# Prompt attention in a hybrid decoder layer: probabilities stationary, or values stationary with two branches side by side

## The chip, the cores and the metric

The kernel runs on one core of one Trainium2 chip. The metric is the time of one execution on the device in microseconds; the time before is the median of three runs.

## The reference, cut to what matters

One layer of a decoder trunk with three parallel branches (HGRN2, S5 and NSA attention), a gated merge and a SwiGLU. The change touches only NSA attention over the prompt: 1024 tokens, 8 heads of 64, two groups of keys and values. Every query attends three times, and gates weigh the three outputs:

```python
o_cmp, p_cmp = attend_dense(q, k_cmp, v_cmp, dist_c, dist_c >= 0, rel_bias)   # 63 compressed blocks
o_sel = sel_attend(q, qpos, idx, kb, vb, rel_bias)      # with 1024 tokens every block is selected: causal
o_win = win_attend_prompt(q, k_win, v_win, rel_bias)    # the last 512 tokens
# each: s = q k^T + bias(distance); p = softmax(s); o = p v
o_c = g[..., 0] * o_cmp + g[..., 1] * o_sel + g[..., 2] * o_win
```

## The kernel before

`build_program` runs stages one after the other on the core, a barrier between them: projections, HGRN, compression, attention of the sample tokens, prompt attention (`prompt_attention_stage`, L1706), S5's gate, trunk. Each stage writes out by hand what every engine does in order, with semaphores between engines.

Prompt attention loops over 8 heads, and in a head over 8 tiles of 128 queries (i, or n counted over all heads). At a head's start TensorE flips the strip of position biases (L1872, L1874), and VectorE copies it to SBUF as `table` (L2011). Then, for tile i:

- `scores` (L1813 to L1826, TensorE): queries (128x128) stationary, keys moving, into PSUM banks 0 to 3. The selected branch has (i + 1) x 128 columns, the window min(i + 1, 5) x 128, the compressed blocks 64.
- `bias_and_max` (VectorE, L1953 adds a bias and takes the row maximum): first the selected scores, then, from L1970 on, the window's and the compressed ones. The negated maxima release `sel_neg` and `win_neg`.
- ScalarE's exponentials with row sums (L1926, L1928, L1929). They release `exp_done`.
- `values`: TensorE transposes the probabilities in pieces of 128x128 (L1845), four in one PSUM bank, banks 4 to 6 in turn; ScalarE copies each chunk of four to `p_sel` or `p_win` (`copy_probs`, L1912) and releases `pt_copied`; TensorE multiplies. The probabilities are stationary and 64 columns of values move: L1857 selected, L1861 window, L1863 compressed, into three 64 column parts of bank 7. Before the pieces of a chunk it waits for that chunk's copy.
- `finish` (VectorE, L1992 to L2005): reciprocal of the sums times the gates, then three operations that scale and add the three parts into `out`; `tile_set` lets the store follow.

The products are plain fp32, and the profile shows each as two records, the transposes as one. The engines run staggered, TensorE in this order:

```python
for i in range(NT):
    scores(h, i)
    if h or i:
        values(*divmod(h * NT + i - 1, NT))
```

ScalarE copies tile n - 1 before it takes the exponentials of tile n; VectorE biases tile n before it finishes tile n - 1. The next `scores` waits for `win_neg` of the tile before, since scores have one set of banks.

The sample attention (L1263) has products with probabilities stationary in 64 columns and values moving in 128: L1531 does one half of the array after the other, L1558 takes the halves in turn.

Of the kernel before, what the change touches and what calls it, by code (L numbers as in the profile page):

```python
# [1705 lines left out]
def prompt_attention_stage(nc, heads_t, qkv, tok, strips, kt_cmp, v_cmp, flip_in, ident_in, out_rows):  # L1706
# [7 lines left out]
    with ExitStack() as ctx:  # L1714
# [24 lines left out]
        cols = sb("cols", [P, 2, 24])  # L1739
# [3 lines left out]
             ("const_in gate_exp gates_set strip_used flip_mm table_set sel_mm win_mm sel_neg win_neg exp_done pt_tr pt_copied o_mm o_read tile_set passed anyc k_zero k_hi k_split q_hi q_split").split()}  # L1743
# [5 lines left out]
        NTB = 4  # L1749

# [8 lines left out]
        for h in range(NH):  # L1759
            for i in range(NT):  # L1760
                n_tiles.append(i + 1 + (i - win_first(i) + 1) + 1)
                base_chunk.append(base_chunk[-1] + (n_tiles[-1] + 3) // 4)
# [37 lines left out]
        def _(pe):  # L1800
            pe.wait_ge(S["const_in"], N_CONST)

            def scores(h, i):

                g, q = h // NR, q_s[:, h % 2, i * P:(i + 1) * P]
                n = h * NT + i
# [21 lines left out]
            def values(h, i):  # L1828

                g = h // NR  # L1830
                n = h * NT + i
                pe.wait_ge(S["exp_done"], 3 * (n + 1))
                tiles = [("s", k) for k in range(i + 1)] + [("w", k) for k in range(i - win_first(i) + 1)] + [("c", 0)]
                for c in range(0, len(tiles), 4):
                    m = base_chunk[n] + c // 4
                    if m >= 3:
                        pe.wait_ge(S["pt_copied"], m - 2)
                    for x, (kind, k) in enumerate(tiles[c:c + 4]):
# [6 lines left out]
                        last = pe.transpose(ps[0:w, 4 + m % 3, x * P:(x + 1) * P], src, ident[:])  # L1845
                    last.then_inc(S["pt_tr"], 1)
                if n >= 1:
                    pe.wait_ge(S["tile_set"], n)

                def copied(x):  # L1850

                    if x % 4 == 0:
                        pe.wait_ge(S["pt_copied"], base_chunk[n] + x // 4 + 1)

                for k in range(i + 1):
                    copied(k)
                    pe.matmul(ps[:, 7, 0:HD], p_all(n, k, P), v_all[:, 0, k, g * HD:(g + 1) * HD], start=(k == 0), stop=(k == i))  # L1857
                w0 = win_first(i)
                for k in range(w0, i + 1):
                    copied(i + 1 + k - w0)  # L1860
                    pe.matmul(ps[:, 7, HD:2 * HD], p_all(n, i + 1 + k - w0, P), v_all[:, 1, k, g * HD:(g + 1) * HD], start=(k == w0), stop=(k == i))  # L1861
                copied(len(tiles) - 1)
                pe.matmul(ps[:, 7, 2 * HD:3 * HD], p_all(n, len(tiles) - 1, NB), vc[:, g * HD:(g + 1) * HD], start=True, stop=True).then_inc(S["o_mm"], 1)  # L1863

            for h in range(NH):
# [12 lines left out]
                for i in range(NT):  # L1878
                    scores(h, i)
                    if h or i:  # L1880
                        values(*divmod(h * NT + i - 1, NT))
            values(NH - 1, NT - 1)

        @block.scalar
        def _(act):
# [12 lines left out]
            def copy_probs(n):  # L1898

                nt = n_tiles[n]  # L1900
                for k0 in range(0, nt, 4):
# [31 lines left out]
        def _(dve):  # L1933
# [21 lines left out]
            def bias_and_max(h, i):  # L1955
                n = h * NT + i
                hi = (i + 1) * P
                c = cols[:, n % 2]
# [10 lines left out]
                dve.tensor_scalar(c[:, 0:1], c[:, 16:17], c[:, 17:18] if hi > BANK else c[:, 16:17], -1.0, ALU.max, ALU.mult).then_inc(S["sel_neg"], 1)  # L1969
                dve.wait_ge(S["win_mm"], n + 1)  # L1970
# [1064 lines left out]
```

## Time and profile before

| | us |
|---|---|
| median of 3 runs | 3226.48 (3195.09 to 3227.96) |
| the profiled execution | 3221.39 |
| its span | 3219.9 |
| TensorE busy | 2870.9 (89%) |
| VectorE busy | 1286.1 (40%) |
| ScalarE busy | 842.7 (26%) |
| prompt attention, from 1624 to 2043 us | 419 |

Durations come from the profiled execution. PE is TensorE's multiplications, PEld its loads of stationary operands, DVE VectorE, ACT ScalarE. Consecutive records of a group overlap, since the duration of one reaches from its issue to its modelled end; the time that one costs in a row of them is the distance between starts.

### The profile page before, as it was taken

The page shows a single profiled execution, that of the slowest core. Times are in us where ns is not written, and L with a number is a line of the kernel's source. Part 1 is how long each engine was busy: PE and PEld are TensorE (multiplying, and loading weights), DVE is VectorE, ACT ScalarE, POOL GpSimd, SP SyncE. Part 2 cuts the span into 40 slices and gives each one's busy share as a digit, 9 for nine tenths or more (in the row PEclk, how much of TensorE's full clock was granted, in tenths as well). Part 3 has the DMA queues.
Part 4 walks back from the last instruction along what each step waited for, and adds up shares of the span by engine and source line. Part 5 has one row for each costly group of instructions (what it writes and reads, how often), then busy time and mean ns, then how long its engine had stood idle before and what let it go on. Part 6 is the DMA issues. An engine that isn't in the chain of part 4 may idle for free. (4 is left out here: it accounts for less than half of the span.)

```text
span 3219.9 us, 46783 instructions
## 1 busy us (share of the span) xinstructions
PE 2870.9 (89%) x17162; PEld 2612.6 (81%) x17162; DVE 1286.1 (40%) x2979; ACT 842.7 (26%) x1580; POOL 439.1 (14%) x570
## 2 busy tenths in 40 slices
PE   7999997999995998769589998769979999999998
PEld 6888997998894667535368887569968999999998
DVE  7555312344343774235255555344452222122221
ACT  4221111111211444334245444232222221011110
POOL 1111002122112332077200000000011000000000
PEclk8999998999995999879889877889989999999999
DMA  3222123322316664277410100154211112211122
GB/s 125 94 67 81 64 91 105 103 73 96 102 47 175 198 197 132 68 212 210 102 59 24 47 24 27 59 196 147 109 67 40 39 46 94 97 51 46 45 101 82
DMA packets 193414, 301.15 MB, mean 94 GB/s; under 512 B 41399, under 2 KB 146294, under 8 KB 192174
## 3 DMA queue, kind: packets, MB, share of 16 engines
q1 hardware_dynamic: 165042, 223.08, 22.3%
q0 software_dynamic: 20400, 63.59, 5.7%
q10 hardware_dynamic: 7820, 12.55, 1.1%
q8 instruction: 82, 1.34, 0.2%
q14 instruction: 70, 0.57, 0.1%
HBM read 231.66 MB, written 71.03 MB: 94 GB/s over the span
## 5 line engine op out<-in xcount | busy, mean ns | idle before, releaser
L2610 PE MATMUL tr_ps<-tr_act_in_r,tr_w_hi 128*128 128x364 f32 (+1 forms) x2496 | 485.4, 330 | 0.0
L2610 PEld LDWEIGHTS tr_ps<-tr_act_in_r,tr_w_hi 128*128 128x128 f32 x2496 | 426.9, 189 | 0.0
L2610 PE MATMUL tr_ps<-tr_wide_r,tr_w_hi 128*128 128x364 f32 (+1 forms) x1632 | 316.9, 329 | 0.0
L2610 PE MATMUL tr_ps<-tr_act_in_r,tr_w_r 128*128 128x364 f32 (+1 forms) x1248 | 278.0, 331 | 31.2 <-POOL tr_act_in_r L2591 23.9
L2610 PEld LDWEIGHTS tr_ps<-tr_wide_r,tr_w_hi 128*128 128x128 f32 x1632 | 278.6, 188 | 0.0
L2610 PEld LDWEIGHTS tr_ps<-tr_act_in_r,tr_w_r 128*128 128x128 f32 x1248 | 217.3, 189 | 34.8 <-issue 24.6
L2761 DVE TENSOR_TENSOR tr_w_r<-tr_w,tr_w_hi 128x1024 fp32r<-128x1024 f32 (+2 forms) x76 | 103.7, 1366 | 330.9 <-ACT tr_w_hi L2683 330.9
L63 PE MATMUL hg_ps<-tokens_hi,hg_gw_r 128*128 128x364 f32 (+1 forms) x576 | 195.9, 340 | 27.2 <-POOL hg_gw_r L2144 18.4
L65 PE MATMUL hg_ps<-tokens_hi,hg_gw_hi 128*128 128x364 f32 (+1 forms) x576 | 191.7, 333 | 0.0
L64 PE MATMUL hg_ps<-tokens_r,hg_gw_hi 128*128 128x364 f32 (+1 forms) x576 | 191.5, 332 | 0.0
L2610 PE MATMUL tr_ps<-tr_wide_r,tr_w_r 128*128 128x364 f32 (+1 forms) x816 | 181.0, 330 | 10.9 <-DVE tr_w_r L2761 10.9
L2683 ACT ACTIVATE tr_w_hi<-tr_w 128x1024 fp32r<-128x1024 f32 (+2 forms) x76 | 89.1, 1174 | 363.1 <-DMA tr_w<-w_down_in 190.2
L63 PE MATMUL np_ps<-np_wt_hi,tokens_r 128*128 128x388 f32 (+1 forms) x432 | 151.2, 350 | 15.8 <-DVE tokens_r L581 15.8
L1234 DVE TENSOR_TENSOR cc_raw_lo<-cc_ps,cc_raw_hi 128x256 fp32r<-128x256 f32 x264 | 98.6, 418 | 156.5 <-ACT cc_raw_hi L1041 156.5
L63 PE MATMUL cc_ps<-cc_raw_hi,cc_w_r 128*128 128x512 f32 (+1 forms) x288 | 126.4, 439 | 29.1 <-DVE cc_raw_lo L1234 26.6
L1359 POOL DMA_DIRECT2D sa_v_pages<-cache_in x256 | 137.1, 536 | 110.7 <-issue 95.9
L2610 PEld LDWEIGHTS tr_ps<-tr_wide_r,tr_w_r 128*128 128x128 f32 x816 | 142.3, 189 | 11.1 <-issue 11.1
L64 PE MATMUL np_ps<-np_wt_r,tokens_hi 128*128 128x388 f32 (+1 forms) x432 | 147.6, 342 | 0.0
L65 PE MATMUL np_ps<-np_wt_hi,tokens_hi 128*128 128x388 f32 (+1 forms) x432 | 147.2, 341 | 0.0
L1041 ACT ACTIVATE cc_raw_hi<-cc_ps 128x256 fp32r<-128x256 f32 x264 | 87.4, 384 | 215.2 <-PE cc_ps L1084 215.1
L63 PEld LDWEIGHTS hg_ps<-tokens_hi,hg_gw_r 128*128 128x128 f32 x576 | 110.7, 192 | 31.9 <-issue 21.8
L1084 PE MATMUL cc_ps<-st_ident,cc_paired 128*128 128x128 f32 x528 | 84.9, 286 | 37.0 <-POOL cc_paired L973 37.0
(514 smaller groups left out, 5379.7 us busy)
## 6 DMA issues: line engine op xcount, KB each, us to landing
cc_pages<-cache_in SPq DMA_DIRECT2D x256, 128.0 KB, 3.3
tr_w<-w_gate_up_in SPq DMA_DIRECT2D x44, 512.0 KB, 3.4
sa_v_pages<-cache_in POOLq DMA_DIRECT2D x256, 64.0 KB, 2.4
sa_k_pages<-cache_in SPq DMA_DIRECT2D x256, 64.0 KB, 2.3
proj_feat<-hg_g_stage POOLq DMA_DIRECT2D x24, 544.0 KB, 3.8
tr_act_in<-proj_feat SPq DMA_DIRECT2D x24, 544.0 KB, 5.0
hg_gw<-w_gates_in SPq DMA_DIRECT2D x24, 512.0 KB, 3.4
tr_w<-w_down_in SPq DMA_DIRECT2D x16, 704.0 KB, 4.1
```

The source lines that it names most:

```text
L63: pe.matmul(out, w_lo, x_hi, start=first, stop=False)
L64: pe.matmul(out, w_hi, x_lo, start=False, stop=False)
L65: return pe.matmul(out, w_hi, x_hi, start=False, stop=last)
L1041: last = act.activation(raw_hi[:, i % 2, g, :, 32 * m:32 * m + 32].rearrange("p j (u c) -> p u j c", u=2), ps[:, at % 4, :].rearrange("p ( ...
L1084: last = pe.transpose(ps[:, x, (2 * u + g) * P:(2 * u + g + 1) * P], paired[:, 2 * m + u, 2 * s + g].rearrange("p t d -> p (t d)"), ident[:])
L1234: last = dve.tensor_tensor(dst, ps[:, at % 4, :].rearrange("p (u g c j) -> p u g j c", u=2, g=2, c=16)[:, :, g], hi, ALU.subtract)
L1359: pool.dma_start(v_pages[:, p % 2, h, 4 * n + a], cache[ids[a]][:, 384:512]).then_inc(v_in[p % 2], 16)
L2610: last = pe.matmul(ps[:, 3 * bs + c, 0:z - a], wp, xp[:, k, a:z], start=(k == 0 and n == 0), stop=(k == len(tiles) - 1 and n == 2))
L2683: act.activation(w_hi[:, s, 0:n], w[:, s, 0:n], ACT.Copy).then_inc(w_hi_set, 1)
L2761: dve.tensor_tensor(w_lo[:, s, 0:n], w[:, s, 0:n], w_hi[:, s, 0:n], ALU.subtract).then_inc(w_split, 1)
```

## The change

`values` makes the values the stationary operand (64 columns) and the transposed probabilities the moving one (128 columns). The output is transposed: 64 value dimensions on partitions by 128 queries. Selected products write to partitions 0 to 63 of bank 6, window products to partitions 64 to 127 of the same columns, and the two are issued in turn as long as both have pieces. The compressed product is issued twice, once for each half. All products of a tile now wait for all its copies. Bank 6 being taken, transposes of probabilities have two banks, 4 and 5. VectorE copies the 128x256 result to a new SBUF buffer `o_t` (`take_outputs`). One tile later TensorE transposes it back into bank 7 (`turn_back`, two transposes) and VectorE finishes from there; `finish` of tile n - 2 stands between the selected and the window part of tile n's bias. The columns of sums and maxima get a third buffer. `ORDER` and `at` keep the order of tiles as it was.

```diff
-        cols = sb("cols", [P, 2, 24])
+        cols = sb("cols", [P, 3, 24])
+        o_t = sb("o_t", [P, 2, 2 * P])
...
+        ORDER = tuple(range(NT))
...
-                    if m >= 3:
-                        pe.wait_ge(S["pt_copied"], m - 2)
+                    if m >= 2:
+                        pe.wait_ge(S["pt_copied"], m - 1)
...
-                        last = pe.transpose(ps[0:w, 4 + m % 3, x * P:(x + 1) * P], src, ident[:])
+                        last = pe.transpose(ps[0:w, 4 + m % 2, x * P:(x + 1) * P], src, ident[:])
                     last.then_inc(S["pt_tr"], 1)
                 if n >= 1:
-                    pe.wait_ge(S["tile_set"], n)
-
-                def copied(x):
-
-                    if x % 4 == 0:
-                        pe.wait_ge(S["pt_copied"], base_chunk[n] + x // 4 + 1)
-
-                for k in range(i + 1):
-                    copied(k)
-                    pe.matmul(ps[:, 7, 0:HD], p_all(n, k, P), v_all[:, 0, k, g * HD:(g + 1) * HD], start=(k == 0), stop=(k == i))
...
-                    pe.matmul(ps[:, 7, HD:2 * HD], p_all(n, i + 1 + k - w0, P), v_all[:, 1, k, g * HD:(g + 1) * HD], start=(k == w0), stop=(k == i))
...
+                    pe.wait_ge(S["o_read"], n)
...
+                sel, win = ps[0:HD, 6, 0:P], ps[HD:P, 6, 0:P]
+
+                pe.wait_ge(S["pt_copied"], base_chunk[n + 1])
+                for k in range(i + 1):
+                    pe.matmul(sel, v_all[:, 0, k, heads], p_all(n, k, P), start=(k == 0), stop=(k == i))
+                    if w0 + k <= i:
+                        pe.matmul(win, v_all[:, 1, w0 + k, heads], p_all(n, i + 1 + k, P), start=(k == 0), stop=(w0 + k == i))
+                for x in range(2):
+                    last = pe.matmul(ps[x * HD:(x + 1) * HD, 6, P:2 * P], vc[:, heads], p_all(n, len(tiles) - 1, NB), start=True, stop=True)
+                last.then_inc(S["o_mm"], 1)
+
+            def turn_back(n):
+
+                pe.wait_ge(S["o_read"], n + 1)
+                if n >= 1:
                     pe.wait_ge(S["tile_set"], n)
...
+                pe.transpose(ps[:, 7, 0:P], o_t[:, n % 2, 0:P], ident[:])
+                pe.transpose(ps[:, 7, P:P + HD], o_t[0:HD, n % 2, P:2 * P], ident[0:HD, 0:HD]).then_inc(S["o_back"], 1)
...
+                for n in range(h * NT, (h + 1) * NT):
+                    scores(n)
+                    if n >= 2:
+                        turn_back(n - 2)
+                    if n >= 1:
+                        values(n - 1)
...
 +                if n >= 2:
+                    finish(n - 2)
                 dve.wait_ge(S["win_mm"], n + 1)
...
+            def take_outputs(n):
                 dve.wait_ge(S["exp_done"], 3 * (n + 1))
+                dve.wait_ge(S["o_mm"], n + 1)
+                if n >= 2:
+                    dve.wait_ge(S["o_back"], n - 1)
+                dve.tensor_copy(o_t[:, n % 2], ps[:, 6, 0:2 * P]).then_inc(S["o_read"], 1)
...
-                dve.wait_ge(S["o_mm"], n + 1)
+                dve.wait_ge(S["o_back"], n + 1)
...
+                    if n >= 2:
+                        take_outputs(n - 2)
+                    bias_and_max(n)
```

On TensorE before, the values of a tile with i = 2: transposes of three selected, three window and one compressed piece (`pa_s_sel`, `pa_s_win`), the products, and the next tile's scores.

```order
L1845 MATMUL pa_ps<-pa_ident,pa_s_sel 128x128 x3
L1845 MATMUL pa_ps<-pa_ident,pa_s_win 128x128 x3
L1845 MATMUL pa_ps<-pa_ident,pa_s_win 63x128
L1857 MATMUL pa_ps<-pa_v_all,pa_p_sel 128x64 x3
L1861 MATMUL pa_ps<-pa_v_all,pa_p_sel 128x64 x3
L1863 MATMUL pa_ps<-pa_vc,pa_p_sel 128x64
L1813 MATMUL pa_ps<-pa_ks_t_r,pa_q_s 128x512
```

On TensorE after, the values of a tile with i = 4, from the end of the scores ahead of them:

```order
L1833 MATMUL pa_ps<-pa_kc_hi,pa_q_s 128x64
L1875 MATMUL pa_ps<-pa_ident,pa_o_t 128x128
L1876 MATMUL pa_ps<-pa_ident,pa_o_t 128x64
L1852 MATMUL pa_ps<-pa_ident,pa_s_sel 128x128 x5
L1852 MATMUL pa_ps<-pa_ident,pa_s_win 128x128 x5
L1852 MATMUL pa_ps<-pa_ident,pa_s_win 63x128
L1863 MATMUL pa_ps<-pa_p_sel,pa_v_all 64x128
L1865 MATMUL pa_ps<-pa_p_sel,pa_v_all 64x128
L1863 MATMUL pa_ps<-pa_p_sel,pa_v_all 64x128
L1865 MATMUL pa_ps<-pa_p_sel,pa_v_all 64x128
```

The two transposes back stand between scores and transposes. Behind the transposes only the products follow, now in turn (L1863 selected, L1865 window), with no other work between.

On VectorE before, the bias of a tile with i = 1, and what follows it:

```order
L1953 ISA pa_s_sel,pa_cols<-pa_ps,pa_table 128x256
L1953 ISA pa_cols 128x1
L1969 TENSOR_SCALAR pa_cols<-pa_cols 128x1
L1953 ISA pa_s_win,pa_cols<-pa_ps,pa_table 128x256
L1953 ISA pa_cols 128x1
L1953 ISA pa_s_win,pa_cols<-pa_ps,pa_table 128x63
L1953 ISA pa_cols 128x1
L1986 TENSOR_SCALAR pa_cols<-pa_cols 128x2
L1992 RECIPROCAL pa_cols<-pa_cols 128x3
L1995 TENSOR_TENSOR pa_cols<-pa_cols,pa_gates 128x3
L2001 TENSOR_SCALAR pa_out<-pa_ps,pa_cols 128x64
L2003 SCALAR_TENSOR_TENSOR pa_out<-pa_ps,pa_cols,pa_out 128x64
```

And after:

```order
L2012 COPY pa_o_t<-pa_ps 128x256
L1970 ISA pa_s_sel,pa_cols<-pa_ps,pa_table 128x256
L1970 ISA pa_cols 128x1
L1986 TENSOR_SCALAR pa_cols<-pa_cols 128x1
L2017 RECIPROCAL pa_cols<-pa_cols 128x3
L2020 TENSOR_TENSOR pa_cols<-pa_cols,pa_gates 128x3
L2026 TENSOR_SCALAR pa_out<-pa_ps,pa_cols 128x64
L2028 SCALAR_TENSOR_TENSOR pa_out<-pa_ps,pa_cols,pa_out 128x64
L2030 SCALAR_TENSOR_TENSOR pa_out<-pa_ps,pa_cols,pa_out 128x64
L1970 ISA pa_s_win,pa_cols<-pa_ps,pa_table 128x256
L1970 ISA pa_cols 128x1
L1970 ISA pa_s_win,pa_cols<-pa_ps,pa_table 128x63
```

The copy is new, and the five instructions of `finish` have moved ahead of the window bias, on whose maximum the next scores wait.

## Rows read from the trace of the kernel before

**Rows 1.** Busy time by stretch: the stage, then three single heads

```profile
core 0: us, PE busy (x) PEld busy (x) DVE busy (x) ACT busy (x) POOL busy (x), PEclk, DMA share, GB/s
1624.00:2043.00 419.00, 384.57 (x2358) 339.75 (x2358) 229.03 (x1099) 205.48 (x607) 6.24 (x7) 0.85 0.09 28
1680.00:1728.00 48.00, 43.25 (x296) 38.27 (x296) 28.61 (x138) 25.79 (x76) 0.92 (x1) 0.96 0.13 39
1827.00:1886.00 59.00, 54.75 (x297) 48.55 (x296) 29.70 (x141) 25.98 (x76) 0.95 (x2) 0.75 0.11 32
1886.00:1943.00 57.00, 52.90 (x300) 46.47 (x299) 28.76 (x135) 25.88 (x76) 0.82 (x1) 0.78 0.10 33
```

**Rows 2.** Groups by line in the stage: busy us, mean ns, idle before, releaser

```profile
L1857 PE MATMUL pa_ps<-pa_v_all,pa_p_sel 128*128 128x64 f32 x576 | 83.9, 296 | 13.9 <-ACT pa_p_sel L1912 13.0
...
L1912 ACT ACTIVATE pa_p_sel<-pa_ps 128x512 f32<-128x512 f32 (+2 forms) x136 | 63.3, 511 | 203.4 <-PE pa_ps L1845 203.2
```

**Rows 3.** Timeline of TensorE, i = 5: start us, us, line, operation, count

```profile
1702.69 0.87 PE L1845 MATMUL pa_ps<-pa_ident,pa_s_sel 128*128 128x128 f32 x6
1703.40 0.82 PE L1845 MATMUL pa_ps<-pa_ident,pa_s_win 128*128 128x128 f32 x6
1704.12 1.52 PE L1857 MATMUL pa_ps<-pa_v_all,pa_p_sel 128*128 128x64 f32 x12
...
1707.05 0.50 PE L1813 MATMUL pa_ps<-pa_ks_t_r,pa_q_s 128*128 128x512 f32 x1
```

**Rows 4.** Timeline of TensorE: scores of i = 1, products of i = 0, next scores

```profile
1678.80 0.39 PE L1813 MATMUL pa_ps<-pa_ks_t_r,pa_q_s 128*128 128x256 f32 x1
...
1680.79 0.41 PE L1857 MATMUL pa_ps<-pa_v_all,pa_p_sel 128*128 128x64 f32 x2 [0.72 <-ACT pa_p_sel L1912]
...
1681.71 0.44 PE L1813 MATMUL pa_ps<-pa_ks_t_r,pa_q_s 128*128 128x384 f32 x1
```

**Rows 5.** Timeline of TensorE in the sample attention: 64 stationary columns, 128 moving

```profile
1547.60 1.90 PE L1531 MATMUL sa_ps<-sa_win,sa_win_pt 128*64 128x128 f32 x8
...
1549.78 1.09 PE L1531 MATMUL sa_ps<-sa_win,sa_win_pt 128*64 128x128 f32 x8
...
1553.62 1.09 PE L1558 MATMUL sa_ps<-sa_v_pages,sa_probs_t 128*64 128x128 f32 x16
1554.65 0.66 PE L1539 MATMUL sa_ps<-st_ident,sa_scores 128*128 128x128 f32 x4
1555.24 0.98 PE L1558 MATMUL sa_ps<-sa_v_pages,sa_probs_t 128*64 128x128 f32 x14
```

**Rows 6.** Timeline of ScalarE beside rows 3: copies, then an exponential

```profile
1703.38 1.09 ACT L1912 ACTIVATE pa_p_sel<-pa_ps 128x512 f32<-128x512 f32 x2 [2.32 <-PE pa_ps L1845]
1704.35 0.64 ACT L1912 ACTIVATE pa_p_win<-pa_ps 128x384 f32<-128x384 f32 x2
1704.88 1.04 ACT L1926 ACTIVATE pa_s_sel<-pa_s_sel,pa_cols 128x896 f32<-128x896 f32 x1
```

**Rows 7.** VectorE: the table's copy by shape, then timeline of bias and finish

```profile
L2011 DVE COPY pa_table<-pa_ps 128x512 f32<-128x512 f32 x24 | 15.1, 684 | 21.8 <-PE pa_ps L1874 21.8
...
1679.83 0.41 DVE L1953 CUSTOM_DVE_ANT_0 pa_s_sel<-pa_ps,pa_table 128x256 f32<-128x256 f32 x1
...
1680.45 0.41 DVE L1953 CUSTOM_DVE_ANT_0 pa_s_win<-pa_ps,pa_table 128x256 f32<-128x256 f32 x1
...
1681.21 0.17 DVE L1992 RECIPROCAL pa_cols<-pa_cols 128x3 f32<-128x3 f32 x1
...
1701.06 0.28 DVE L2001 TENSOR_SCALAR pa_out<-pa_ps,pa_cols 128x64 f32<-128x64 f32 x1 [1.66 <-PE pa_ps L1863]
1701.42 0.28 DVE L2003 SCALAR_TENSOR_TENSOR pa_out<-pa_ps,pa_cols,pa_out 128x64 f32<-128x64 f32 x1
```

**Rows 8.** Timeline of TensorE at the low clock, i = 7

```profile
1984.29 1.97 PE L1845 MATMUL pa_ps<-pa_ident,pa_s_sel 128*128 128x128 f32 x8
...
1987.33 3.51 PE L1857 MATMUL pa_ps<-pa_v_all,pa_p_sel 128*128 128x64 f32 x16
...
1993.52 0.58 PE L1813 MATMUL pa_ps<-pa_ks_t_r,pa_q_s 128*128 128x256 f32 x1
```

More of the change, by code:

```diff
@@ L1759, in prompt_attention_stage @@
         for h in range(NH):
-            for i in range(NT):
+            for i in ORDER:
                 n_tiles.append(i + 1 + (i - win_first(i) + 1) + 1)
@@ L1801, in _, with scores @@
             pe.wait_ge(S["const_in"], N_CONST)
-            def scores(h, i):
+            def scores(n):
+                h, i = at(n)
                 g, q = h // NR, q_s[:, h % 2, i * P:(i + 1) * P]
-                n = h * NT + i
                 if n >= 1:
@@ L1863, in values @@
-                pe.matmul(ps[:, 7, 2 * HD:3 * HD], p_all(n, len(tiles) - 1, NB), vc[:, g * HD:(g + 1) * HD], start=True, stop=True).then_inc(S["o_mm"], 1)
+                    pe.wait_ge(S["o_read"], n)
+                w0 = win_first(i)
+                heads = slice(g * HD, (g + 1) * HD)
+                sel, win = ps[0:HD, 6, 0:P], ps[HD:P, 6, 0:P]
[4 more added lines that the diff above has]
+                        pe.matmul(win, v_all[:, 1, w0 + k, heads], p_all(n, i + 1 + k, P), start=(k == 0), stop=(w0 + k == i))
@@ L1877, in _ @@
                 pe.wait_ge(S["q_split"], h + 1)
[L1878 to L1882, printed above, removed]
+                for n in range(h * NT, (h + 1) * NT):
[4 more added lines that the diff above has]
+                        values(n - 1)
+            turn_back(NH * NT - 2)
+            values(NH * NT - 1)
+            turn_back(NH * NT - 1)
         @block.scalar
@@ L2013, in _ @@
                 dve.drain().then_inc(S["table_set"], 1)
-                for i in range(NT):
-                    bias_and_max(h, i)
-                    if h or i:
-                        finish(*divmod(h * NT + i - 1, NT))
-                    if i == NT // 2 + 1 and h + 1 < NH:
+                for n in range(h * NT, (h + 1) * NT):
+                    if n >= 2:
+                        take_outputs(n - 2)
+                    bias_and_max(n)
+                    if n % NT == NT // 2 + 1 and h + 1 < NH:
                         queries_lo(h + 1)
-            finish(NH - 1, NT - 1)
+            for n in range(NH * NT - 2, NH * NT):
+                take_outputs(n)
+                finish(n)
 LB_FLOOR = 1e-30
```

36 lines of the change are left out of this document (17 added, 19 removed).

## The prediction

> **What bounds the kernel now.** I read the page first (TensorE busy 89% of a span of 3219.9 us), then the busy time by stretches, the groups by line, the waits, and one head's timeline engine by engine. The changed stage runs from 1624 to 2043 us, 419 us or 13% of the span, and TensorE is busy 384.57 us of it, VectorE 229.03, ScalarE 205.48 [rows 1]. So TensorE sets the pace. Its clock decides how fast: the mean granted clock is 0.85 there. The clock has two levels, 1.2 and 2.4 GHz, so a mean c says that 2(1 - c) of the time was low: 0.30 x 419 = 126 us. One head took 48 us at 0.96 and others 59 us at 0.75 and 57 us at 0.78 [rows 1]: 29.5 - 3.8 = 25.7 us more of low clock cost 11 us, 0.43 us each (0.42 by the other head). A head without any low clock takes 48 - 3.8 x 0.42 = 46.4 us, an entirely low one 46.4 / 0.58 = 80 us; the 126 low us are 1.6 of 8 heads' work.
>
> Within a head, tile i (0 to 7) has i + 1 probability pieces for the selected branch, min(i + 1, 5) for the window and one compressed piece: 3, 5, 7, 9, 11, 12, 13, 14, together 74. The time of a piece falls into two parts, the transposes with the copies behind them, and the value products. The groups by line show ScalarE idle 203 us before its copies, waiting for transposes, while the first products waited only 13.0 us for copies [rows 2]. So ScalarE has throughput to spare; what counts is how long one chain of transposes and copies takes, and how much of it TensorE covers.
>
> **Value products, a gain.** At full clock the products of 12 pieces run from 1704.12 to 1707.05, 2.93 us [rows 3], those of 3 pieces from 1680.79 to 1681.71, 0.92 us [rows 4]. Linear between them: 0.223 a piece + 0.25 a tile, so 74 x 0.223 + 8 x 0.25 = 18.5 us a head. Each product is two records of 64 moving columns.
> The new shape (64 values columns stationary, 128 moving, output in 64 partitions) isn't in this stage, but it is in the sample attention. There 8 records in one half of the array take 1.09 us, (1.09 - 0.27) / 7 = 0.117 us from start to start, and 16 records that alternate between the halves also take 1.09 us, 0.82 / 15 = 0.0545 [rows 5]. The order of the changed kernel alternates selected and window products, and its two compressed ones: 2 x 30 + 2 x 8 = 76 products, 152 records; only the 6 selected products of tiles 5 to 7 that have no window partner, 12 records, stand alone. Sum: 152 x 0.0545 + 12 x 0.117 = 9.7 us. The 16 alternating records occupy 1.03 us until the next group starts, 0.16 more than 16 x 0.0545 [rows 5]; I charge that at each tile's end, 1.3 us. New total 11.0, gain 7.5 us a head. Bounds: with no overlap of the halves 164 x 0.117 + 1.3 = 20.5, a loss of 2.0; I take the overlapped row, because it has the same shape and order.
> The Trainium skill (TensorEngine Tiling, Key Properties) says that changing the tiling mode drains TensorE, and against this change that would count twice a tile. By it the sum is what stands above: the 0.16 us fits such a drain, and the other switch falls into the wait for the copies.
>
> **Turning back, a loss.** 64 x 2 transposes are added. 12 transposes and the wait behind them fill 1.43 us, six alone 0.71 [rows 3], so 0.1 to 0.12 each, and with a smaller row count in the second I take 0.3 a tile: 2.4 us a head (bounds 0.2 and 0.6, the second if each transpose costs a full isolated 0.27).
>
> **Waiting for all copies, the loss that decides.** Before, the products of the first four pieces start when the first copy has landed; the later copies lie under them: transposes start 1702.69, products 1704.12 [rows 3]. After, tile n's products wait for all its copies, and PSUM has two banks for transposes in place of three, so the third chunk's transposes wait for the first copy. No other TensorE work stands between the transposes and the products. Tile 5 [rows 3, 6]: the first copy starts 0.69 after the first transpose; it takes 0.60 (two back to back 1.09), so the third chunk's transposes start at 0.69 + 0.60 + 0.1 = 1.39; another 0.70 to its copies at 2.09, which take 0.64; 0.12 for the semaphore (as after the first copy before): 2.85 instead of 1.43, 1.4 us more. The same working by tile: 0 for tile 0 (one chunk), 0.1 and 0.4 (two chunks, the second's copy now waited for), 0.7, 1.2, 1.4, 1.5, 1.6. Sum 6.9 us a head. Bounds: 5 if copies overlap better, 9 if each handover costs 0.1 more.
> The Trainium skill (TensorEngine Tiling, PSUM Bottleneck) warns that array tiling speeds up TensorE but not the emptying of PSUM. The trace agrees in direction, though by latency and not by a full ScalarE. That rule alone, without the gain's size, gives no number.
>
> **VectorE, a smaller loss.** It gets a PSUM to SBUF copy of 128x256 (the 128x256 bias pass takes 0.41, the table's 128x512 copy 0.684 [rows 7]; I take 0.41), and the finish of tile n - 2 now stands between the selected and the window bias of tile n. TensorE's next scores wait for the window maximum. Finish costs some 0.41 for its two small operations and 3 x 0.36 [rows 7], 1.5 us. For large tiles this lies under 5 to 6 us of TensorE. For tile 1 the loop is 0.1 + 0.5 (scores) + 0.05 + 0.62 (selected bias) + 1.5 + 0.76 (window bias) = 3.5, against 1681.71 - 1678.80 = 2.9 before [rows 4]. So +0.6 there, +0.3 at tile 2, +0.4 at tile 0: 1.3 us a head; bounds 0.5 and 3. Queued behind the inserted finish are the window bias and then ScalarE's window exponential, which still waits for the copies of the tile before anyway. `tile_set` now comes one tile later, for POOL's store and SP's loads of the next queries; a head of 48 us hides that, and at the stage's very end some 1.5 us stay, once, within the rounding of the sum.
>
> **Sum.** Full clock: -7.5 + 2.4 + 6.9 + 1.3 = +3.1 us a head. Low clock: 14 pieces cost 3.04 us of transposes and 6.19 us of products [rows 8], 0.442 a piece, 32.7 a head. The alternating shape isn't there at low clock; alone it is (1.90 - 0.27) / 7 = 0.23 [rows 5], and half of that if the halves still overlap: 152 x 0.115 + 12 x 0.23 + 2.4 = 22.6, gain 10. Turning back 4, copies 6 (they hide less than transposes do at either clock, about 1 us a tile from tile 3 on), VectorE 0.5: +0.5 a head. Together 6.4 x 3.1 + 1.6 x 0.5 = +21 us.
> One term more: TensorE's busy share falls. Before, low stretches start after its gaps at head boundaries and in small tiles, and the same kernel had heads at 0.96 and at 0.75 [rows 1]. With a gap of about 1.5 us in each large tile I expect some more low time. One whole head's work more at low clock would cost (80 - 46.4) = 34 us; one less would gain as much. I put in a quarter of one, +8. The execution's own time is 3221.39 (span 3219.9), 5 below the median of 3226.48. 3221.4 + 21 + 8 = 3250 us, 0.7% over the median. Other stages are untouched.
>
> **Rivals.**
> A, faster: the wait for all copies costs less than 0.1 us a tile, because transposes, copies and turning back pipeline better than my chain. Then -7.5 + 2.4 + 1 = -4 a head, -33 us: 3188. It decides from a wait below 0.5 us a tile. Against it: the program has nothing to run in that wait, and its parts are measured [rows 3, 6]. 0.08.
> B, no change: the chain is right but costs 5 a head, VectorE's part is hidden, and the clock is as before or slightly better: +3 to +8 us, 3228. 0.20.
> C, the clock: gaps in every tile bring two more heads' work to the low level, +21 + 68: 3310. For it: two heads of eight were half low with fewer gaps. Against it: in the sample attention, with gaps too, the alternating groups ran at full clock. 0.14.
> D, the halves don't overlap: 152 x (0.117 - 0.0545) = 9.5 a head more, 3221 + 21 + 76 = 3318. Against it: the alternating groups [rows 5]. 0.05.
> That the change doesn't do what it says is excluded by the instruction order.
>
> **How the numbers follow.** My forecast has 0.53: half of it below 3259 and half not quite, since its spread of the clock is some 20 us either way (3230 to 3275). One per cent, 32 us, is what a measurement of this kernel can tell from no change; the three runs before differ by 33. Faster by over 1% (below 3194): most of A, 0.07. Slower (over 3259): C, D and 0.22 of the forecast, 0.41. Within: 0.52. The range leaves out the far half of C and D and of A: 3205 to 3300.
>
> **What would show it.** In the changed trace: product records of 64x128 at 0.05 to 0.06 from start to start; TensorE idle before the products of tiles 4 to 7, about 1 us each, ended by the ScalarE copy, some 50 us in all where 13.0 stood; ScalarE's wait for transposes still above 150 us; full-clock heads of 49 to 51 us. Wrong if that idle time is below 25 us, if a full-clock head takes under 46 us, or if TensorE first waits for VectorE in large tiles.

## The result and the profile after

The changed kernel took 3245.74 us (median of 10 runs, 3239.98 to 3255.71), the kernel before 3218.22 us (10 runs, 3195.09 to 3227.96). The ratio is 1.009, 95% interval 1.0065 to 1.0114: slower by 0.9%, against 0.7% in the prediction (3250 us). The profiled execution took 3240.92 us, 19.5 more than that of before (3221.39).

Busy time by stretch, of the changed kernel: its stage, and one whole head. The last three numbers of a row are the granted clock, the DMA share and GB/s.

```profile
core 0: us, PE busy (x) PEld busy (x) DVE busy (x) ACT busy (x) POOL busy (x), PEclk, DMA share, GB/s
1624.00:2059.00 435.00, 351.37 (x2608) 266.73 (x2608) 256.29 (x1155) 208.11 (x605) 6.34 (x8) 0.91 0.09 27
1737.90:1791.80 53.90, 43.15 (x328) 32.77 (x328) 32.56 (x147) 26.30 (x76) 0.89 (x1) 0.94 0.11 35
```

Beside [rows 1]: TensorE is busy 351 us instead of 385, VectorE 256 instead of 229, and the stage is longer all the same. From its first scores (1624.29 us before, 1621.96 now) to the store of its last output (2044.15 and 2058.90) it takes 437 us instead of 420. TensorE's time without work grew from 34 to 84 us. And the clock is higher, 0.91 for 0.85: 2(1 - c) of the stretch is at the low level, 78 us now, 126 before. To compare heads I take the low clock out, as the prediction did: length minus 0.42 x 2(1 - c) x length. The head above gives 53.9 - 0.42 x 0.12 x 53.9 = 51.2 us at full clock, that of [rows 1] 46.4. So the change costs 4.8 us a head at full clock (3.1 predicted), some 38 in eight, and the clock gives 48 x 0.42 = 20 back. Their sum, 18, stands beside the 17 us that the stage grew; the other 2.5 us of the execution lie in stages that the change does not touch (2.3 less ahead of this one, 4.8 more behind it).

Groups by line in the stage, of the changed kernel: products, transposes, VectorE's new copy, turning back.

```profile
L1863 PE MATMUL pa_ps<-pa_p_sel,pa_v_all 128*64 128x128 f32 x576 | 86.2, 302 | 46.9 <-ACT pa_p_win L1929 27.9 <-ACT pa_p_sel L1929 19.0
...
L1852 PE MATMUL pa_ps<-pa_ident,pa_s_win 128*128 128x128 f32 x240 | 47.0, 304 | 7.5 <-ACT pa_p_sel L1929 7.5
...
L2012 DVE COPY pa_o_t<-pa_ps 128x256 f32<-128x256 f32 x64 | 27.3, 426 | 80.0 <-PE pa_ps L1867 72.4 <-ACT pa_s_win L1945 4.2 <-ACT pa_s_win L1946 1.7
...
L1875 PE MATMUL pa_ps<-pa_ident,pa_o_t 128*128 128x128 f32 x64 | 22.0, 343 | 1.2 <-DVE pa_o_t L2012 1.2
```

The idle time before the products is 46.9 us where 13.9 stood [rows 2], all of it ended by ScalarE's copies. The 7.5 us ahead of the window transposes are new: the third chunk waits until the first has been copied out of its bank. VectorE's copy takes 426 ns and itself waits 80 us; TensorE waits for it 1.2 us in all.

Timeline of the changed kernel, i = 5, the tile of [rows 3, 6], on TensorE:

```profile
1706.04 0.33 PE L1875 MATMUL pa_ps<-pa_ident,pa_o_t 128*128 128x128 f32 x1
1706.30 0.27 PE L1876 MATMUL pa_ps<-pa_ident,pa_o_t 64*128 64x64 f32 x1
1706.50 0.87 PE L1852 MATMUL pa_ps<-pa_ident,pa_s_sel 128*128 128x128 f32 x6
1707.21 0.38 PE L1852 MATMUL pa_ps<-pa_ident,pa_s_win 128*128 128x128 f32 x2
1707.85 0.66 PE L1852 MATMUL pa_ps<-pa_ident,pa_s_win 128*128 128x128 f32 x4 [0.25 <-ACT pa_p_sel L1929]
1709.33 0.29 PE L1863 MATMUL pa_ps<-pa_p_sel,pa_v_all 128*64 128x128 f32 x1 [0.83 <-ACT pa_p_win L1929]
...
1709.46 0.27 PE L1863 MATMUL pa_ps<-pa_p_sel,pa_v_all 128*64 128x128 f32 x1
1709.49 0.27 PE L1865 MATMUL pa_ps<-pa_p_sel,pa_v_all 128*64 128x128 f32 x1
1709.57 0.27 PE L1863 MATMUL pa_ps<-pa_p_sel,pa_v_all 128*64 128x128 f32 x1
...
1711.12 0.50 PE L1820 MATMUL pa_ps<-pa_ks_t_r,pa_q_s 128*128 128x512 f32 x1
```

And on ScalarE:

```profile
1707.19 1.09 ACT L1929 ACTIVATE pa_p_sel<-pa_ps 128x512 f32<-128x512 f32 x2 [2.59 <-PE pa_ps L1852]
1708.54 0.64 ACT L1929 ACTIVATE pa_p_win<-pa_ps 128x384 f32<-128x384 f32 x2 [0.26 <-PE pa_ps L1852]
```

Read it downwards. Turning back fills 1706.04 to 1706.50, 0.46 us. From the first transpose to the first product it is 2.83 us (1.43 in [rows 3]): eight pieces fit into two banks, the third chunk starts 1.35 after the first, its copies run 1708.54 to 1709.18, and only then does a product start. The products run 1.79 us (2.93 in [rows 3]), with a record of each half of the array every 0.11 us.

The starts of the other tiles, read in the same way in the head whose first transposes start at 1680.96 (before: 1679.52), give this, in us:

| i | 0 | 1 | 2 | 3 | 4 | 5 | 6 |
|---|---|---|---|---|---|---|---|
| transposes to products, before | 1.27 | 1.44 | 1.43 | 1.44 | 1.44 | 1.43 | 1.50 |
| after | 1.27 | 1.59 | 1.86 | 2.12 | 2.61 | 2.83 | 2.93 |
| added | 0 | 0.15 | 0.43 | 0.68 | 1.17 | 1.40 | 1.43 |
| products to next scores, before | 0.92 | 1.36 | 1.82 | 2.26 | 2.70 | 2.93 | |
| after | 1.55 | 0.95 | 1.17 | 1.39 | 1.61 | 1.79 | |

Only at i = 0 is the lower part longer: there the scores that follow wait for VectorE, whose window maximum now comes behind the inserted finish. The same wait in the next head:

```profile
1738.93 0.41 PE L1820 MATMUL pa_ps<-pa_ks_t_r,pa_q_s 128*128 128x384 f32 x1 [0.96 <-DVE pa_cols L2005]
```

And the clock in that head, which runs from 1737.9 to 1791.8, in three parts:

```profile
1737.90:1751.00 13.10, 10.18 (x79) 7.82 (x77) 9.44 (x44) 6.86 (x23) 0.89 (x1) 1.00 0.44 141
1751.00:1782.00 31.00, 24.80 (x197) 18.57 (x197) 19.84 (x88) 15.54 (x40) 0.00 (x0) 1.00 0.00 1
1782.00:1791.80 9.80, 8.16 (x55) 6.37 (x55) 3.29 (x17) 3.91 (x15) 0.00 (x0) 0.65 0.00 0
```

The tiles up to i = 6, each with its new gap before the products, run at the high level throughout. The low time lies at the passage to the next head, behind the 2.67 us in which that head's first scores (1777.27 to 1779.94) wait for VectorE's copy of the table.

### The profile page after: what moved, and what is told of

Read it like the earlier page. It is cut to its first block and busy times, and to the rows that moved or that the text cites. A ratio compares the mean times of both kernels' runs of the same rounds, so it can differ in the third digit from the quotient of the medians.

```text
span 3239.4 us, 47486 instructions
## 1 busy us (share of the span) xinstructions
PE 2845.9 (88%) x17418; PEld 2547.8 (79%) x17418; DVE 1314.9 (41%) x3043; ACT 845.8 (26%) x1580; POOL 439.0 (14%) x570
## 5 line engine op out<-in xcount | busy, mean ns | idle before, releaser
L1863 PE MATMUL pa_ps<-pa_p_sel,pa_v_all 128*64 128x128 f32 x576 | 86.2, 302 | 46.9 <-ACT pa_p_win L1929 27.9
```

The costliest lines, as they stand in the source:

```text
L1863: pe.matmul(sel, v_all[:, 0, k, heads], p_all(n, k, P), start=(k == 0), stop=(k == i))
```

## The experiments

Each ratio is to the kernel before, timed on the same chip beside it. "Full-clock head" is a head's length with the low clock taken out as above. Changed kernel: 51.2; before: 46.4.

Two things help to weigh what follows. A stage row starts at 1624 us in every run, while the stage's first scores start anywhere from 1618 to 1630, since the stages ahead of it vary. So this table measures each stage from its first scores to its last store. And one head is a small sample, so the table gives the mean of the six heads between the first store and the seventh; they lie within 0.7 us of their mean, in a_three within 0.9. The low time is 2(1 - c) of the stage, good to some 4 us, since c has two digits.

| run | stage, us | of it low, us | full-clock head, mean of six |
|---|---|---|---|
| before | 420 | 126 | 46.5 |
| changed | 437 | 79 | 51.1 |
| a_chunk | 418 | 100 | 47.1 |
| a_pairs | 411 | 99 | 46.8 |
| b_wait_all | 501 | 221 | 51.4 |
| a_late | 429 | 69 | 50.3 |
| a_pairs_late | 379 | 30 | 46.1 |
| a_chunk_late | 390 | 47 | 46.6 |
| a_halves | 459 | 64 | 54.5 |
| a_noturn | 436 | 140 | 47.2 |
| a_pl_noturn | 359 | 36 | 43.2 |
| a_three | 449 | 135 | 49.5 |

### The wait for all copies

**a_chunk** waits for each chunk's copy as the kernel before did, and leaves the rest of the change as it is.

```diff
-                pe.wait_ge(S["pt_copied"], base_chunk[n + 1])
+                landed = [0]
...
+                def copied(x):
+                    c = x // 4 + 1
+                    if c > landed[0]:
+                        pe.wait_ge(S["pt_copied"], base_chunk[n] + c)
+                        landed[0] = c
...
+                    copied(k)
                     pe.matmul(sel, v_all[:, 0, k, heads], p_all(n, k, P), start=(k == 0), stop=(k == i))
                     if w0 + k <= i:
+                        copied(i + 1 + k)
...
```

> The changed kernel, but each product waits only for the chunk of copies that it reads, as before the change. Pieces stand in the old order, selected first, so that the first window product already needs the second or third chunk. Theory 1 (the wait for all copies decides, some 7 us a head): part of it comes back, 1 to 2 us a head, so 8 to 16 us under the changed kernel's 1.009 of before, at a ratio of 1.004 to 1.007. Rival (TensorE's own work or VectorE's inserted finish decides): no change, 1.009.

Measured: 3224.5 us, ratio 1.0013 (0.9989 to 1.0037), 0.8% less than the changed kernel and below what was expected. The products among its groups by line:

```profile
L1871 PE MATMUL pa_ps<-pa_p_sel,pa_v_all 128*64 128x128 f32 x576 | 89.2, 302 | 12.7 <-ACT pa_p_sel L1939 12.1
```

Its stage and one head by stretch:

```profile
1624.00:2045.00 421.00, 368.77 (x2619) 276.91 (x2617) 259.53 (x1167) 209.64 (x607) 6.24 (x7) 0.88 0.09 28
1740.80:1795.00 54.20, 47.96 (x328) 36.11 (x328) 32.50 (x148) 26.43 (x76) 0.87 (x1) 0.84 0.11 35
```

The idle time before the products falls from 46.9 to 12.7 us. The full-clock head is 54.2 - 0.42 x 0.32 x 54.2 = 46.9, 4.3 us less. But the clock fell with it (0.91 to 0.88 in the stage), so the stage is only 19 us shorter where eight heads would give 34.

**a_pairs** also transposes the pieces in the order in which the products take them (selected, window, selected, ...), so that the first copy serves two pairs.

```diff
-                tiles = [("s", k) for k in range(i + 1)] + [("w", k) for k in range(i - win_first(i) + 1)] + [("c", 0)]
+                npair = i - win_first(i) + 1
+                tiles = [(b, k) for k in range(npair) for b in "sw"] + [("s", k) for k in range(npair, i + 1)] + [("c", 0)]
...
```

> The same waits by chunk, and the pieces are transposed in pairs (selected 0, window 0, selected 1, ...), so that every chunk of four holds two complete pairs and only the last chunk's products stand behind the last copy. Theory 1: of the 1.6 to 1.8 us of products behind the wait in a large tile all but 0.4 to 0.6 comes under the copies: 5 to 6 us a head, 40 to 50 us in all, which makes it faster than before the change, ratio 0.993 to 0.997. Rival (VectorE or ScalarE takes over as the bound): a gain of under 20 us against the changed kernel, ratio above 1.003.

Measured: 3217.57 us, ratio 0.9995 (0.9967 to 1.0024). Expected was 0.993 to 0.997; missed. One head of a_pairs in three parts, and the next head whole:

```profile
1738.50:1752.00 13.50, 11.60 (x61) 8.83 (x60) 7.29 (x34) 5.73 (x20) 0.89 (x1) 0.62 0.42 137
1752.00:1782.00 30.00, 25.85 (x206) 19.45 (x204) 20.84 (x91) 16.24 (x42) 0.00 (x0) 1.00 0.00 1
1782.00:1791.30 9.30, 8.33 (x65) 6.66 (x66) 4.34 (x25) 4.12 (x15) 0.00 (x0) 0.82 0.01 2
1791.30:1842.50 51.20, 44.69 (x330) 33.81 (x332) 32.64 (x149) 26.18 (x76) 0.89 (x1) 0.90 0.11 37
```

The full-clock head (last row) is 51.2 - 0.42 x 0.20 x 51.2 = 46.9, that of a_chunk: the pairing by itself brings nothing there. The other rows cut one head in three: the low clock stands at its two ends, 0.62 in the first 13.5 us and 0.82 in the last 9, and never in the middle.

The start of the same head shows what TensorE waits for now (timeline of a_pairs, scores of i = 2):

```profile
1739.51 0.66 PE L1820 MATMUL pa_ps<-pa_ks_t_r,pa_q_s 128*128 128x384 f32 x1 [0.96 <-DVE pa_cols L2018]
```

They wait for VectorE's window maximum there in every head but the first (0.70 to 0.96 us). The changed kernel has this wait too; with the copies out of the way, now and then a larger tile's scores wait as well (0.46 us at most).

**b_wait_all** puts the suspected wait alone into the kernel before.

```diff
+                pe.wait_ge(S["pt_copied"], base_chunk[n + 1])
...
-                    if x % 4 == 0:
-                        pe.wait_ge(S["pt_copied"], base_chunk[n] + x // 4 + 1)
+                    return
```

> The kernel before with one edit: the products of a tile wait for all its copies, nothing else is changed (three banks, probabilities stationary). Theory 1: by the same chain with three banks the wait adds 0, 0.1, 0.4, 0.6, 0.9, 1.0, 1.1 and 1.3 us to tiles 0 to 7, 5.4 us a head, 43 us, ratio 1.011 to 1.015. Rival (the wait is mostly hidden by something else, as the exponentials): under 15 us, ratio below 1.005.

Measured: 3305.12 us, ratio 1.0254 (1.0219 to 1.0288), about twice what was expected. The products among its groups by line:

```profile
L1858 PE MATMUL pa_ps<-pa_v_all,pa_p_sel 128*128 128x64 f32 x576 | 94.8, 321 | 51.4 <-ACT pa_p_win L1913 34.0 <-ACT pa_p_sel L1913 17.4
```

Its stage and one head by stretch:

```profile
1624.00:2129.00 505.00, 429.49 (x2362) 374.50 (x2361) 232.95 (x1103) 205.16 (x607) 6.39 (x8) 0.78 0.07 23
1695.50:1756.50 61.00, 51.90 (x298) 45.14 (x298) 29.06 (x138) 25.67 (x76) 0.89 (x2) 0.81 0.10 31
```

The wait itself costs what it should: 51.4 - 13.9 = 37.5 us more idle, and the full-clock head is 61.0 - 0.42 x 0.38 x 61.0 = 51.3, 4.9 more, 39 in eight. The other half is the clock: 0.44 x 505 = 222 us low for 126, 96 x 0.42 = 40 us. The sum, 79, is near the 81 by which the stage grew. Here low stretches reach into the large tiles: from 1756.5 to 1787.5, when the transposes of i = 4 have just begun, the clock stands at 0.50.

### VectorE's inserted finish

**a_late** is the changed kernel with the finish of tile n - 2 behind the window bias. **a_pairs_late** and **a_chunk_late** make the same edit in a_pairs and a_chunk.

```diff
-                if n >= 2:
-                    finish(n - 2)
                 dve.wait_ge(S["win_mm"], n + 1)
...
                 dve.tensor_scalar(c[:, 1:3], c[:, 18:20], -1.0, None, ALU.mult).then_inc(S["win_neg"], 1)
+                if n >= 2:
+                    finish(n - 2)
```

> The changed kernel with finish moved behind the window bias. Theory 1 prices the inserted finish at 1.3 us a head: 10 us faster than the changed kernel, ratio 1.005 to 1.007. Rival (VectorE's order is the main loss): 25 us or more faster, ratio at or below 1.001. Third possibility: slower, because the output columns come free later.

> Pieces in pairs with waits by chunk, and finish behind the window bias. In the trace of the pairs alone the next scores waited for the window maximum (0.46 us at one large tile), so VectorE had become the bound. Theory: with finish behind, the rest of the predicted gain comes: 15 to 25 us faster than the pairs alone, ratio 0.992 to 0.995. Rival (ScalarE's chain of copies and exponentials, or the clock, bounds now): the same 0.9995 within 5 us.

> The changed kernel with waits by chunk (the old piece order) and the finish behind the window bias; against the run with pairs and the same two edits (0.9906) only the order of the transposed pieces differs. Theory: the pairing of pieces counts at full clock for next to nothing (full-clock heads 46.9 with waits by chunk, 46.9 with pairs), so this gives full-clock heads of 46.3 to 46.6 us, and the ratio to the kernel before is 0.990 to 0.994 if TensorE's low clock stays near 32 us in the stage. Rival one: the pairs are needed, because the first window product stands second in the order and waits for the second copy; then full-clock heads are 47 us or more. Rival two: the clock decides; full-clock heads as in the theory, but some 100 low us in the stage, and a ratio of 0.998 to 1.002.

Measured: a_late 3231.54 us, ratio 1.004 (1.0018 to 1.0062), a little below what was expected; its interval just clears that of the changed kernel. a_pairs_late 3189.75 us, ratio 0.9906 (0.9875 to 0.9937), below what was expected. a_chunk_late 3192.46 us, ratio 0.9927 (0.9904 to 0.995), as expected. The last two beat both kernels, but not by work: at full clock their heads are those of the kernel before (46.1 and 46.6 beside 46.5 in the table). What they gain over it is low time, 30 and 47 us where 126 stood. One head of a_late by stretch:

```profile
1740.10:1794.30 54.20, 44.67 (x328) 33.93 (x328) 32.53 (x147) 25.99 (x76) 0.89 (x1) 0.91 0.11 35
```

The stage of a_pairs, then that of a_pairs_late, one head, and that head's start:

```profile
1624.00:2041.00 417.00, 362.58 (x2621) 273.28 (x2620) 259.53 (x1168) 209.06 (x607) 6.24 (x7) 0.88 0.09 29
1624.00:2008.00 384.00, 334.26 (x2619) 254.73 (x2618) 258.72 (x1167) 206.30 (x607) 6.55 (x8) 0.96 0.10 31
1732.20:1779.80 47.60, 41.84 (x329) 31.91 (x329) 32.27 (x147) 25.87 (x76) 0.89 (x1) 0.96 0.12 40
1732.20:1745.00 12.80, 11.43 (x96) 8.66 (x96) 10.28 (x50) 7.67 (x22) 0.89 (x1) 1.00 0.45 145
```

The stage of a_chunk_late and one head:

```profile
1624.00:2013.00 389.00, 343.11 (x2611) 258.71 (x2610) 256.50 (x1162) 206.98 (x607) 6.67 (x8) 0.94 0.10 30
1730.50:1778.40 47.90, 42.39 (x329) 31.85 (x328) 32.33 (x146) 25.99 (x76) 0.84 (x1) 0.96 0.12 39
```

Full-clock heads: a_late 50.1 (1.1 less than the changed kernel), a_pairs_late 46.0 and a_chunk_late 46.3 (0.9 and 0.6 less than without the edit). By the means of six heads it is 0.8, 0.7 and 0.5. So the finish costs somewhat under 1 us a head, as far as work goes. Yet the stage of a_pairs_late is 32 us shorter than that of a_pairs. The rest is the clock, 0.96 for 0.88: the first 13 us of a head stand at 1.00 where 0.62 stood. In both pairs of runs the low stretch at the head's start went when the waits of the small tiles for VectorE went (7.8 us in all in a_pairs, 0.9 in a_pairs_late). That they cause it is not shown, and two kernels speak against it. The changed kernel has such waits (6.2 us in all) and a head start at 1.00, and taking them out of it (a_late) moved its low time by only 10 us. The kernel before has hardly any (0.9 us), and yet it fell to the low level at the start of the head that begins at 1728 (1730.5 to 1740.5 at 0.50).

What the pairing of a_pairs_late adds to a_chunk_late is small: the intervals overlap, and of the 10 us between the stages 4 are work (0.5 us a head) and the rest is clock.

### The order of the products

**a_halves** issues all selected products, then all window products.

```diff
                 for k in range(i + 1):
                     pe.matmul(sel, v_all[:, 0, k, heads], p_all(n, k, P), start=(k == 0), stop=(k == i))
-                    if w0 + k <= i:
-                        pe.matmul(win, v_all[:, 1, w0 + k, heads], p_all(n, i + 1 + k, P), start=(k == 0), stop=(w0 + k == i))
+                for k in range(i + 1 - w0):
+                    pe.matmul(win, v_all[:, 1, w0 + k, heads], p_all(n, i + 1 + k, P), start=(k == 0), stop=(w0 + k == i))
```

> The changed kernel with all selected products of a tile before all window products, so that the halves of the array don't take turns (only the two compressed ones do). 60 of 76 products, 120 records a head, go from 0.0545 to 0.117 us: 7.5 us a head, 60 us in all, ratio about 1.028. Rival (the turn between the halves gives nothing here): 1.009.

Measured: 3270.07 us, ratio 1.0173 (1.0111 to 1.0235): 0.8% over the changed kernel, where 1.9% was expected. Timeline of TensorE, i = 4:

```profile
1707.05 0.95 PE L1863 MATMUL pa_ps<-pa_p_sel,pa_v_all 128*64 128x128 f32 x7 [0.72 <-ACT pa_p_win L1929]
1707.73 0.32 PE L1865 MATMUL pa_ps<-pa_p_sel,pa_v_all 128*64 128x128 f32 x1
1707.83 0.27 PE L1863 MATMUL pa_ps<-pa_p_sel,pa_v_all 128*64 128x128 f32 x1
1707.89 0.27 PE L1865 MATMUL pa_ps<-pa_p_sel,pa_v_all 128*64 128x128 f32 x1
...
1708.11 0.49 PE L1865 MATMUL pa_ps<-pa_p_sel,pa_v_all 128*64 128x128 f32 x3
...
1709.33 0.50 PE L1820 MATMUL pa_ps<-pa_ks_t_r,pa_q_s 128*128 128x512 f32 x1
```

The tile takes 2.28 us here and 1.61 in turn, so issuing in turn is worth 0.67 us at i = 4. The first seven selected records and the eighth (1707.83) are 0.78 / 7 = 0.11 us apart. From 1707.73 window records (L1865) start among the last three selected ones (L1863), which stand ahead of them in the program. The expectation had no overlap at all between the blocks, and that was too much: the full-clock head grew by 3.4 us (54.5 for 51.1), where 7.5 was expected.

### Turning back

**a_noturn** leaves out, in the changed kernel, the two transposes that turn the outputs back (after the first tile), so the prompt attention's outputs are not computed; its times say only what the two transposes cost. **a_pl_noturn** leaves out the same two in a_pairs_late.

```diff
+                if n:
+                    pe.sem_inc(S["o_back"], 1)
+                    return
                 pe.transpose(ps[:, 7, 0:P], o_t[:, n % 2, 0:P], ident[:])
```

> The changed kernel with the two transposes that turn the outputs back issued for the first tile only; the others are left out (the outputs of prompt attention are not computed). Price measured in the changed kernel's trace: 0.46 us from the first of them to the next transpose, 3.7 us a head against the 2.4 predicted: 25 to 30 us faster than the changed kernel, ratio 0.999 to 1.001. Rival (another engine fills the time): under 15 us, ratio above 1.004.

> The kernel with pairs, waits by chunk and late finish, and the two transposes that turn the outputs back left out after the first tile (so the prompt attention's outputs are not computed): 63 tiles x 0.46 us as timed in the trace = 29 us. Theory: they stand on TensorE's path, so full-clock heads fall by 3.7 us from 46.3 to 42.6, and the ratio falls from 0.9906 to 0.980 to 0.984 unless the low clock grows. Rival: TensorE then only waits longer for ScalarE's exponentials and the full-clock head falls by under 1 us: ratio 0.988 to 0.991. If the heads fall as in the theory and the time does not, the low clock in the stage must have grown by some 60 us, as in the earlier run without turning back.

Measured: a_noturn 3239.72 us, ratio 1.0064 (1.0032 to 1.0096), 0.3% below the changed kernel where about 0.9% was expected; the two intervals overlap, so by time alone nothing is shown. a_pl_noturn 3165.44 us, ratio 0.9854 (0.9832 to 0.9875), 0.5% below a_pairs_late; expected was 0.980 to 0.984. Stage and one head of a_noturn:

```profile
1624.00:2064.00 440.00, 351.21 (x2493) 271.35 (x2491) 259.70 (x1167) 211.90 (x607) 6.49 (x8) 0.84 0.09 27
1743.10:1797.40 54.30, 43.88 (x312) 33.73 (x312) 32.52 (x148) 26.65 (x76) 0.87 (x1) 0.84 0.11 35
```

And of a_pl_noturn:

```profile
1624.00:1977.00 353.00, 306.63 (x2473) 237.38 (x2469) 250.47 (x1146) 204.69 (x598) 6.24 (x7) 0.95 0.11 33
1716.60:1761.10 44.50, 38.69 (x315) 29.94 (x313) 32.05 (x148) 25.99 (x76) 0.91 (x2) 0.96 0.13 42
```

Full-clock heads are 54.3 - 0.42 x 0.32 x 54.3 = 47.0, 4.2 less than with them, and 44.5 - 0.42 x 0.08 x 44.5 = 43.0, 3.0 less than a_pairs_late. Timed in the trace they are 8 x 0.46 = 3.7. So they stand on TensorE's path. In a_noturn the stage did not get shorter all the same (436 us for 437), since the clock went from 0.91 to 0.84: 140 low us for 79, 26 us. In a_pl_noturn the clock stayed (0.96 and 0.95) and the stage fell from 379 to 359 us, close to eight heads' 23. Its rows end 31 us earlier than those of a_pairs_late, but 10 of these lie ahead of the stage.

### A third bank for the transposes

**a_three** gives the transposes a third bank again (7; before the change it was 6), and puts the turned-back outputs into the free columns of bank 6. The products must then wait until VectorE has finished the tile before.

```diff
-                    if m >= 2:
-                        pe.wait_ge(S["pt_copied"], m - 1)
+                    if m >= 3:
+                        pe.wait_ge(S["pt_copied"], m - 2)
...
-                        last = pe.transpose(ps[0:w, 4 + m % 2, x * P:(x + 1) * P], src, ident[:])
+                        last = pe.transpose(ps[0:w, (4, 5, 7)[m % 3], x * P:(x + 1) * P], src, ident[:])
...
                     pe.wait_ge(S["o_read"], n)
+                    pe.wait_ge(S["tile_set"], n)
...
```

> The changed kernel with the turned back outputs beside the outputs in bank 6 (products then wait for finish of the tile before), so that transposes keep three banks. The third chunk needs no copy first: 0.3 to 0.5 us in tiles 3 to 7, 2 us a head, 12 to 16 us in all, ratio 1.004 to 1.006. Rival (the banks cost nothing, since copies queue on ScalarE anyway): 1.009.

Measured: 3256.34 us, ratio 1.0123 (1.0079 to 1.0166); expected was 1.004 to 1.006, missed. The products among its groups by line:

```profile
L1864 PE MATMUL pa_ps<-pa_p_sel,pa_v_all 128*64 128x128 f32 x576 | 86.8, 303 | 55.6 <-ACT pa_p_win L1930 34.5 <-ACT pa_p_sel L1930 10.8 <-DVE pa_out L2031 10.3
```

Its stage by stretch:

```profile
1624.00:2072.00 448.00, 367.40 (x2610) 287.05 (x2609) 259.20 (x1160) 207.80 (x607) 6.25 (x8) 0.85 0.08 26
```

TensorE at i = 5, at full clock, and the head that it belongs to:

```profile
1826.78 0.88 PE L1852 MATMUL pa_ps<-pa_ident,pa_s_sel 128*128 128x128 f32 x6
1827.49 0.82 PE L1852 MATMUL pa_ps<-pa_ident,pa_s_win 128*128 128x128 f32 x6
1829.23 0.29 PE L1864 MATMUL pa_ps<-pa_p_sel,pa_v_all 128*64 128x128 f32 x1 [0.92 <-ACT pa_p_win L1930]
...
1803.30:1857.40 54.10, 43.95 (x332) 34.45 (x328) 33.04 (x149) 26.22 (x76) 0.89 (x1) 0.91 0.11 35
```

The bank wait of 7.5 us is gone, and the products wait 8.7 us more in its place, 10.3 of their idle time ended by the finish (`pa_out`). But these sums mix both levels of the clock. At full clock the third bank does save time: from the first transpose to the first product it is 2.34, 2.45 and 2.55 us at i = 4 to 6, where 2.61, 2.83 and 2.93 stood. The full-clock head is 54.1 - 0.42 x 0.18 x 54.1 = 50.0, 1.2 less than the changed kernel's (1.6 by the means of six), beside the 2 that were expected. What the expectation missed is the clock: 0.85 instead of 0.91, 135 low us for 79, 24 us more, against some 13 saved.

## Why the prediction was right, and where not

The forecast was 3250 us and the measurement 3245.74; the ratio of 1.009 lies within its one per cent, near the edge. Point by point, a head at full clock:

- **Waiting for all copies**, +6.9 predicted. Tile by tile 0, 0.1, 0.4, 0.7, 1.2, 1.4, 1.5 stood against 0, 0.15, 0.43, 0.68, 1.17, 1.40, 1.43. With 1.5 for i = 7 (by the stage's last tile, 3.10 us where 1.61 stood) it is 6.8. This term held, and b_wait_all and a_chunk show it from both sides (+4.9 and -4.3 a head; neither difference contains the wait for a bank). The "50 us in all" before the products measured 46.9.
- **Value products**, -7.5 predicted. The table gives 0.41, 0.65, 0.87, 1.09 and 1.14 for i = 1 to 5; 0.18 for i = 0 (0.74 us there when VectorE isn't waited for, in a_late) and about 1.1 each for i = 6 and 7 (1.09 by the stage's last tile; i = 6 is put down as the same): 6.5. The row of the sample attention, 0.0545 from start to start, held here, as two records every 0.11 us.
- **Turning back**, +2.4 predicted: the term that was mis-sized. The step took 0.3 us a tile from the pitch of transposes in a long row. Two alone take 0.46, since the second starts 0.26 behind the first and the next transposes 0.20 behind that: 3.7 a head. It was inside its bounds (0.2 to 0.6).
- **VectorE**, +1.3 predicted: 1.1 by the head of a_late, 0.8 by the mean of six. 0.8 of it is seen at the one place, between the scores of i = 1 and those of i = 2 (1.55 against 0.74 in the table's first column). The prediction put +0.6 there and 3.5 us for the whole loop, which takes 4.00 (1679.78 to 1683.78); the +0.3 at tile 2 isn't seen.
- **The sum**: -6.5 + 6.8 + 3.7 + 1.1 = +5.1 (4.8 with 0.8 for VectorE), beside 4.8 from the two heads and 4.6 from the means of six, where +3.1 was predicted.
- **The clock**, +8 us predicted, measured -20. The step that failed is the one from a lower busy share to more low time: "With a gap of about 1.5 us in each large tile I expect some more low time." The changed kernel has a gap before the products in every tile and less low time, and in the head shown above none of it lies among the gaps of tiles 1 to 6. The prediction landed by luck in this: the error of the clock (28 us) and the under-sized work (38 us where +21 stood, and 2.5 us outside the stage) largely cancelled. With the clock of before it would have been 3221 + 38 = 3259, inside the range, but at the border that the prediction drew to "slower".

Rival A falls (the wait isn't hidden: 46.9 us), and so does D (the halves overlap: 1.79 us at i = 5). Rival B had 5 a head for the copies and VectorE hidden; neither is so. Rival C had the right question and the wrong sign for this kernel: b_wait_all, with like gaps (51.4 us in all) before the longer products, did fall to 0.78.

What stays open is why the clock falls. Full-clock heads of 46.4 (before) to 47.0 stood at 0.84 to 0.88 in the stage, those of 43.0 to 46.3 at 0.94 to 0.96, those of 51.2 and 51.3 at 0.91 and 0.78. Neither a busier nor an idler TensorE puts them in order. Where a head was cut into parts (a_pairs, the changed kernel), the low clock stood at one end or both, where the table is built and the small tiles run; in b_wait_all it also held through large tiles. In the changed kernel six of the seven later heads have a low stretch that begins within 6 us of the start of the 2.67 us wait for the table (1782.5 and 1777.27, to half a microsecond, in the head shown), and a_pairs_late has this too; that wait is the same in all the runs, so it does not say why one stretch lasts a few microseconds and another over 30. No run isolated what starts or ends them.

## What to carry to other kernels

A faster operand shape does not pay if it makes the group wait for its last input: keep the waits by chunk, and let the order of the work meet the order in which the inputs land. Here the same change with waits by chunk, and with VectorE's late work behind the maximum that TensorE waits for, is 0.7% faster than before instead of 0.9% slower (0.9% faster with the pieces in pairs too). As far as work goes that only brings it level with the kernel before, 46.1 to 46.6 us a head beside 46.5: the rest came from the clock, for which these runs give no rule. Where TensorE's clock takes part, size an edit by heads with the low clock taken out, and measure a stage from its own first instruction; edits worth a few microseconds of work came with 20 to 40 us of clock in either direction.

## What the runs showed of the hardware

- Products with 64 stationary columns in the two halves of the array run at 0.055 us from start to start when issued in turn (the changed kernel, i = 5), and 0.11 in one half alone (a_halves). By the profile's start times TensorE also starts a product of the other half ahead of earlier ones in program order, in a_halves: the window record at 1707.73 stands before three selected ones. The Trainium skill (TensorE: Matmul & The Clock Gate, Part 3) describes matmuls as keeping strictly to program order; the starts in this trace do not, by up to three records, though only between different halves.
- The stage's low time went from 126 to 221 us by the edit of a wait (before to b_wait_all) and from 99 to 30 by the place of five small VectorE instructions (a_pairs to a_pairs_late). By the heads of [rows 1] each low microsecond costs 0.42.
- Two isolated transposes (128x128 and 64x64, between scores and other transposes) cost 0.46 us in the changed kernel, not two pitches of 0.12.
